# One of four weight sums per form pair made by an accumulating transfer inside SBUF

## The edit

GpSimd issues, for every form turn, a transfer from one block of slot 2 onto one block of slot 3 of `raw` that adds as it writes; it starts when both slots have landed. VectorE waits for that transfer and makes the other three sums, one of them now by a subtraction, from its result. GpSimd issues these transfers between its other tasks; in the last half they alternate with loads of rows for the final normalisation. Two orders beside it change as well: ScalarE's wait before it rounds the forms is the same in all turns, and at the first half's end of a down projection VectorE takes the remainders of slots 0 and 1 ahead of the additions of that half's results.

```diff
@@ -463,6 +463,13 @@
                 turn_loads(1, r + (first + n + 1 - FORMS_FROM), r)
             for r in ORDER[1][-2:]:
                 turn_loads(1, first + n + ORDER[1].index(r), r)
+
+        def column_sums(pool, l, h, r):
+
+            turn = TURN[f"down{l}"] + h * (KF // RING) + ORDER[h].index(r)
+            pool.wait_ge(raw_landed[2], turn * 32 + 32)
+            pool.wait_ge(raw_landed[3], turn * 32 + 32)
+            pool.dma_start(raw[:, 3, BANK:CE], raw[:, 2, BANK:CE], accum_op=ALU.add).then_inc(column_sum, 16)
 
         def load_rows(eng, n, columns):
 
@@ -888,15 +895,13 @@
         def forms_act(a, l, turn, r, i):
 
             splits(a, turn, [0, 1])
-            if r > FORMS_FROM + 1:
+            if i >= 2:
                 a.wait_ge(pair_done, i - 1)
-            elif i >= 2:
-                a.wait_ge(pair_done, i)
             g = 2 * r + 1
             a.wait_ge(ffn[l].lo, g + 2)
             nc.scalar.activation(forms_hi[:, r % 2], forms[:, 8 * g:8 * g + 7, :], ACT.Copy).then_inc(forms_rounded, 1)
             splits(a, turn, [2])
-            a.wait_ge(column_sum, i + 1)
+            a.wait_ge(column_sum, 16 * (i + 1))
             splits(a, turn, [3])
             if i >= 1:
                 a.wait_ge(pair_done, i)
@@ -915,11 +920,10 @@
             b21, b22, b11, b12 = raw[:, 2, 0:BANK], raw[:, 2, BANK:CE], raw[:, 3, 0:BANK], raw[:, 3, BANK:CE]
             if i >= 1:
                 v.wait_ge(sums_split, i)
-            nc.vector.tensor_tensor(sums[:, 0], b11, b12, ALU.add).then_inc(sums_made, 1)
-            nc.vector.tensor_tensor(b12, b12, b22, ALU.add).then_inc(column_sum, 1)
+            v.wait_ge(column_sum, 16 * (i + 1))
+            nc.vector.tensor_tensor(sums[:, 1], b11, b12, ALU.add).then_inc(sums_made, 1)
             v.wait_ge(sums_made, 3 * i + 1)
-            nc.vector.tensor_tensor(sums[:, 1], sums[:, 0], b22, ALU.add).then_inc(sums_made, 1)
-            v.wait_ge(sums_made, 3 * i + 2)
+            nc.vector.tensor_tensor(sums[:, 0], sums[:, 1], b22, ALU.subtract).then_inc(sums_made, 1)
             nc.vector.tensor_tensor(sums[:, 2], sums[:, 1], b21, ALU.add).then_inc(sums_made, 1)
             splits(v, turn, [2, 3])
             v.wait_ge(sums_rounded, i + 1)
@@ -1146,6 +1150,9 @@
                                             ALU.subtract).then_inc(lo_ready, 1)
             first_low(0, "up0")
             load_down_rows(pool, 0, "down0")
+            for h in range(2):
+                for r in range(FORMS_FROM, FORMS_TO):
+                    column_sums(pool, 0, h, r)
             first_low(1, "w_in")
             first = TURN["w_in"]
             pool.wait_ge(norms[1].lo, KD // 2 + 1)
@@ -1179,10 +1186,13 @@
                     w_in_lows(first + KD, (0, 1))
             first_low(2, "up1")
             load_down_rows(pool, 2, "down1")
+            for r in range(FORMS_FROM, FORMS_TO):
+                column_sums(pool, 1, 0, r)
             pool.wait_ge(res, 3 * 16)
             for i, v in enumerate((norm_g, norm_b)):
                 for c in range(4):
                     cols = slice(c * BANK, (c + 1) * BANK)
+                    column_sums(pool, 1, 1, FORMS_FROM + 4 * i + c)
                     pool.wait_ge(chunks_done, (TURN["down1"] + KF // RING + 1 + 4 * i + c) * RING)
                     pool.dma_start(rows[:, i, cols], broadcast_rows(v[1, 1:2, cols])).then_inc(rows_landed[3], 16)
 
@@ -1556,20 +1566,24 @@
                     if h == 0:
 
                         if n % 2 == 1:
+                            splits(v, turn, [0, 1])
                             v.wait_ge(res, 16 * n)
+                            for b in range(4):
+                                add(h, b)
+                                if b >= 2:
+                                    splits(v, turn, [b])
+                            return
                         add(h, 0)
                         add(h, 1)
-                        if n % 2 == 0:
-                            stat(v, s, h, 0)
-                            stat(v, s, h, 1)
+                        stat(v, s, h, 0)
+                        stat(v, s, h, 1)
                         splits(v, turn, [0])
                         add(h, 2)
                         splits(v, turn, [1])
                         add(h, 3)
                         splits(v, turn, [2])
-                        if n % 2 == 0:
-                            stat(v, s, h, 2)
-                            stat(v, s, h, 3)
+                        stat(v, s, h, 2)
+                        stat(v, s, h, 3)
                         splits(v, turn, [3])
                         return
 
```

## The computation

```python
def conv_ffn(h, w_up, dw, w_down):
    u = causal_depthwise_conv(h @ w_up, dw)
    gate, val = jnp.split(u, 2, axis=-1)
    return (jax.nn.silu(gate) * val) @ w_down

y = conv_ffn(x, ffn_w_up[i], ffn_dw[i], ffn_w_down[i])
x = layer_norm(ALPHA * x + y, norm_g[i, 1], norm_b[i, 1])
```

## Where the time went without the edit

| | before |
|---|---|
| measured time, median of 3 | 2034.39 us (2033.86 to 2034.51) |
| the profiled execution: time, span | 2033.88 us, 2032.1 us |
| TensorE (PE) busy | 2009.3 us, 99% |
| VectorE (DVE) busy | 1608.4 us, 79% |
| ScalarE (ACT) busy | 1060.2 us, 52% |
| GpSimd (POOL) busy | 219.1 us, 11% |
| 830 to 848 us (form turns): PE / DVE / ACT busy of 18.00 us | 18.00 / 17.00 / 11.56 us |

### Its profile

How to read it: one execution, slowest core, us unless ns; L and a number is a source line. 1 busy time by engine, 2 the same in 40 slices (tenths; PEclk the granted TensorE clock), 3 DMA queues, 4 the chain that set the end, 5 groups by cost and what they waited for, 6 DMA issues and landing times.

```text
span 2032.1 us, 35559 instructions
## 1 busy us (share of the span) xinstructions
PE 2009.3 (99%) x11344; PEld 1729.1 (85%) x11344; DVE 1608.4 (79%) x2519; ACT 1060.2 (52%) x1379; POOL 219.1 (11%) x140
## 2 busy tenths in 40 slices
PE   9999999999999999999999999999999999999997
PEld 8877888888888888878899988888888888888886
DVE  5477677677777769989899998677777777789998
ACT  4455464444444445656666665544444444446564
POOL 1000000000000000000199950000000000000001
PEclk9999999999999999999999999999999999999999
DMA  8534546655665666656466656555665666566674
GB/s 265 190 128 133 189 153 194 199 186 179 201 188 176 196 196 229 208 185 207 149 186 185 180 176 199 171 184 181 200 192 176 193 198 185 181 233 202 204 225 158
DMA packets 346699, 384.00 MB, mean 189 GB/s; under 512 B 23248, under 2 KB 269568, under 8 KB 345810
## 3 DMA queue, kind: packets, MB, share of 16 engines
q1 hardware_dynamic: 344320, 373.12, 58.5%
q0 software_dynamic: 1712, 7.34, 1.2%
q10 hardware_dynamic: 576, 2.36, 0.3%
HBM read 380.24 MB, written 2.10 MB: 188 GB/s over the span
## 4 chain that ended last, share of the span: by engine, by line
PE 95%; DVE 3%; ACT 1%; issue 1%; DMA 0%; POOL 0%; ACTq 0%; POOLq 0%; DVEq 0%
PE ps L419 32%; PE ps L415 16%; PE ps L261 9%; PE ps L1945 9%; PE ps L262 8%; PE ps L263 8%; PE ps L315 3%; PE ps L317 3%; PE ps L316 3%; PE ps L276 1%; PE ps L278 1%; PE ps L277 1%; DVE w_lo L229 1%; PE ps L804 0%; PE ps L1846 0%
## 5 line engine op out<-in xcount | busy, mean ns | idle before, releaser
L224 ACT ACTIVATE w_hi<-raw 128x1024 fp32r<-128x1024 f32 x704 | 741.3, 1058 | 594.2 <-PE ps L419 265.8
L229 DVE TENSOR_TENSOR w_lo<-raw,w_hi 128x1024 fp32r<-128x1024 f32 x636 | 769.2, 1222 | 287.3 <-ACT w_hi L224 282.3
L419 PE MATMUL ps<-xT,w_hi 128*128 128x512 f32 x2800 | 960.7, 394 | 0.0
L415 PE MATMUL ps<-xT,w_lo 128*128 128x256 f32 x2800 | 749.7, 277 | 0.0
L419 PEld LDWEIGHTS ps<-xT,w_hi 128*128 128x128 f32 x2800 | 513.2, 188 | 107.2
L415 PEld LDWEIGHTS ps<-xT,w_lo 128*128 128x128 f32 x2800 | 525.9, 188 | 14.9
L261 PE MATMUL ps<-w_hi,hT 128*128 128x512 f32 x604 | 237.8, 394 | 0.8 <-DVE x L712 0.7
L262 PE MATMUL ps<-w_lo,hT 128*128 128x512 f32 x604 | 235.6, 390 | 0.0
L263 PE MATMUL ps<-w_hi,hT 128*128 128x512 f32 x604 | 235.3, 390 | 0.0
L1945 PE MATMUL ps<-xT,w_hi 128*128 128x256 f32 x1024 | 186.7, 284 | 1.6 <-DVE xT L834 1.4
L1945 PEld LDWEIGHTS ps<-xT,w_hi 128*128 128x128 f32 x1024 | 160.3, 192 | 2.6 <-DVE xT L834 2.1
(11 more groups left out here) (228 smaller groups left out, 2032.3 us busy)
## 6 DMA issues: line engine op xcount, KB each, us to landing
raw<-in_ffn_w_up_dram SPq DMA_DIRECT2D x704, 256.0 KB, 3.2
raw<-in_ffn_w_down_dram SPq DMA_DIRECT2D x352, 256.0 KB, 3.8
raw<-in_conv_w_in_dram SPq DMA_DIRECT2D x128, 256.0 KB, 3.1
raw<-in_attn_wq_dram SPq DMA_DIRECT2D x64, 256.0 KB, 3.3
raw<-in_attn_wo_dram SPq DMA_DIRECT2D x64, 256.0 KB, 3.3
raw<-in_conv_w_out_dram SPq DMA_DIRECT2D x64, 256.0 KB, 3.6
raw<-in_attn_wk_dram SPq DMA_DIRECT2D x16, 256.0 KB, 5.5
raw<-in_attn_wv_dram SPq DMA_DIRECT2D x16, 256.0 KB, 3.8
```

The costliest lines, as they stand in the source:

```text
L224: nc.scalar.activation(w_hi[:, slot, :], raw[:, slot, :], ACT.Copy).then_inc(hi_ready, 1)
L229: v.tensor_tensor(w_lo[:, slot, :], raw[:, slot, :], w_hi[:, slot, :].bitcast(F32), ALU.subtract).then_inc(lo_ready, 1)
L415: nc.tensor.matmul(ps[:, bank, 0:T], wl, xT[:, k, 0:T], start=False, stop=False, skip_group_check=True)
L419: mm = nc.tensor.matmul(ps[:, bank, :], wh, xT[:, k, :], start=(k == 0), stop=(k == KD - 1), skip_group_check=True)
```

## Timing with the edit

New time over old: 1.074, so slower.

The changed kernel takes 2186.06 us (median of 3 runs, 2181.28 to 2186.92) against 2034.39 us before: a ratio of 1.074, with a 95% interval of 1.0725 to 1.0754. It is slower by 152 us.

What follows compares the result with a forecast made beforehand. The prediction took the reload loop of 12.15 us to outlast TensorE's 10.30 us turn: 52 us in 28 repeats, plus 6 us late starts, less 12 us slack and 2 us gained, is 44 us: 2078 us, range 2040 to 2112 us.

Steps and rivals of the forecast that it cites:

- a loop of 12.15 us for a form turn: Slot 3's reload in the form turns: 1.85 us more than TensorE's turn, repeated 28 times, 52 us.
- the addition saved on VectorE: Form turns: about 0.63 us in each of 32 turns, off the path, giving back 2 us at most.
- The sums and remainders: In the reload loop: 1.9 us for VectorE's three sums, 2.35 us for the remainders of slots 2 and 3.
- The load, taken as 3.8 us: In the reload loop: slot 3's new load, from its start to its landing, 3.8 us.
- The transfer, taken as 4.1 us: In the reload loop: the adding transfer's landing, estimated from one GpSimd transfer of that size inside SBUF, 4.1 us.
- The doubt that I had named: The reload loop's latency: 2 us more or less, the main doubt behind the range 2040 to 2112 us.
- The slack and the late start: Each half: first turn about 1.5 us late, 6 us in all; slack of 3.0 us hides 12 us in all.

## Looking back

### Why the prediction was wrong

The prediction was 2078 us with a range of 2040 to 2112 us; the measured time is 2186 us. It went by a loop of 12.15 us for a form turn: 1.9 us of sums, 2.35 us of remainders, 3.8 us for the load and 4.1 us for the transfer, in 28 repeats (four halves of eight form turns). The direction and the mechanism were right; the terms of the load and of the transfer were each about 1.5 us too small.

**The main cause.** A slot of `raw` is loaded anew only when its remainder is made; the load must land before the adding transfer starts, the transfer must land before VectorE makes the sums, and VectorE's order puts the sums ahead of the remainders that release the next load. This closed loop took 15.44 us a turn in the first half of the changed kernel, where TensorE's own work took 10.30 us before. TensorE starts each form turn's products of the slot pair (form products, the lines from L315 on) with one on `w_hi`. These are the starts in the first half, for its first and its last form turn; the first two lines are of the kernel before, the others of the changed kernel:

```profile
799.41 0.39 PE L315 MATMUL ps<-w_hi,forms_hi 128*128 128x512 f32 x1
871.51 0.39 PE L315 MATMUL ps<-w_hi,forms_hi 128*128 128x512 f32 x1
...
802.86 0.77 PE L315 MATMUL ps<-w_hi,forms_hi 128*128 128x512 f32 x1 [3.06 <-DVE w_lo L229]
910.94 0.47 PE L315 MATMUL ps<-w_hi,forms_hi 128*128 128x512 f32 x1 [2.52 <-DVE w_lo L229]
```

The two lie 72.1 us apart before and 108.1 us in the changed kernel. In the other three halves it is 73.2, 72.8 and 72.8 us before, and 107.9, 107.0 and 105.9 us in the changed kernel: 138 of the 152 us lie in these 28 repeats.

With the transfer alone replaced by VectorE's addition the kernel took 2031.58 us. With 32 adding transfers of the same size at the same moments, onto a place for which nothing in the loop waits, it took 2032.91 us. So it is not the traffic but the wait that costs. With a plain copy in place of the adding transfer, which leaves the addition out but keeps the waits, it took 2156.09 us (one run). With two of the sums moved behind the remainders, so that the loop is shorter and the work of VectorE the same, it took 2139.6 us.

**That the addition saved on VectorE would give next to nothing: nothing speaks against it, but no run shows it alone.** TensorE waited 1.4 us for remainders at its form products in the whole span before, so there was little to win. The forecast took 2 us off for this and held one more to be possible from VectorE's new order at the end of a projection's first half. With VectorE's addition put back and the edits beside the transfer kept, the kernel was 2.5 us faster than the one before (2031.58 against 2034.09 us, ratio 0.9988, 0.9979 to 0.9998), so these 2.5 us are not the addition's. TensorE's 1.4 us of waits are gone there, and 2.4 us of the gain lie in the first form turns of the last three halves, where ScalarE's changed wait acts, an edit that the forecast had left out. No run parts it from VectorE's new order.

**The sums and remainders, 1.9 and 2.35 us: right.** In the chain of waits of the changed kernel they take 835.24 - 830.94 = 4.30 us together.

**The load, taken as 3.8 us: too small.** That is the median of one load from its issue to its landing. A slot is filled by two loads issued one after the other, and GpSimd has to see that they landed before it can issue its transfer. From the end of the second remainder to the start of the transfer the chain has seven stretches in the first half, of 5.06 to 5.61 us, 5.3 us on average: 0.33 us for the first issue, 4.1 us for the landing of the second load, 0.49 us for GpSimd, and small steps. The step that failed is that a median of one transfer was put in where the path has a pair of them and an answer behind it: 1.5 us too little, 42 us in 28 repeats.

**The transfer, taken as 4.1 us: too small.** The same seven turns show 4.61 to 6.57 us, 5.7 us on average, and the median of all 32 is 5.6 us: again 1.5 us too little, 42 us in all. The 4.1 us came from one plain transfer in an early stage of the kernel. A plain copy at the place of the adding transfer landed in 4.7 us, and the kernel took 2156 us; so some 0.9 us are the adding. The loads beside it cost more. In the first form turn of either second half no load was under way when the transfer was issued (the share of the DMA engines was 0.00 in the microsecond from 926.10 us on), and there the adding transfer landed in 3.5 us both times, the copy in 2.3 us both times. The first of these in the chain of the changed kernel:

```profile
926.09 3.52 DMA raw<-raw
```

In the other turns loads ran beside it. Here are six stretches of the changed kernel from the issue at 840.58 us to the landing (us; busy us and count of PE, PE's weight loads, DVE, ACT and POOL; granted clock; mean share of the DMA engines; GB/s):

```profile
840.60:841.60 1.00, 1.00 (x6) 0.84 (x5) 0.00 (x0) 0.00 (x0) 0.81 (x1) 1.00 0.77 203
841.60:842.60 1.00, 1.00 (x7) 0.81 (x6) 0.00 (x0) 0.00 (x0) 0.00 (x0) 1.00 0.67 223
842.60:843.60 1.00, 1.00 (x6) 0.84 (x5) 0.00 (x0) 0.00 (x0) 0.00 (x0) 1.00 1.05 336
843.60:844.60 1.00, 1.00 (x6) 0.65 (x4) 0.00 (x0) 0.00 (x0) 0.00 (x0) 1.00 1.08 250
844.60:845.60 1.00, 0.19 (x1) 0.00 (x0) 0.00 (x0) 0.00 (x0) 0.00 (x0) 1.00 0.47 92
845.60:847.10 1.50, 0.00 (x0) 0.00 (x0) 0.06 (x1) 0.16 (x1) 0.00 (x0) 1.00 0.05 8
```

VectorE had made the remainders of slots 0 and 1 at 836.8 to 839.2 us, which released their loads, and the DMA engines' share was 0.67 to 1.08 until 844.6 us. So about 2 us of the 5.6 go with the loads' traffic, by turns of the same kernel with and without it; no run changed the loads alone. The doubt that I had named, 2 us of latency, was too narrow for two terms that erred the same way, by 3.0 us together. And 2 us in 28 repeats are 56 us, which would have put the upper end of the range at 2134 us and not at 2112.

The Trainium skill, page "DMA: Bandwidth & Descriptors", section "Anatomy of one DMA — SWDGE (gpsimd) path", puts a transfer issued by GpSimd at about 2.0 us plus its bytes over 436 GB/s, which is 2.6 us for 256 KB as an estimate from that page. The traces come near it only where no load was under way, with 2.3 us for the plain copy; among the loads the copy took 4.7 us and the adding transfer 5.6 us, and these are what counts in the loop. With the page's figure in place of the 4.1 us the predicted loop would have been 10.65 us, and the predicted loss smaller still. The same page, section "SWDGE vs HWDGE vs iDMA", says that a transfer which accumulates can only be issued by GpSimd; every adding transfer in the runs here was.

**The slack and the late start: forecast to take 6 us off together; they added some 6 us.** The forecast started each half 1.5 us late and let 3.0 us of slack hide that and more, once in each half. In the first half the first sums came 5.82 us later than before (799.56 against 793.74 us) and TensorE's first form product 3.45 us later, so the slack hid 2.4 us. The slack was near its size; the start was much later. In the first half of the other projection TensorE started its form turns 2.4 us later, counted from the form turns before, and in the two second halves it was not late: 6 us in all.

**What the forecast had not counted: the clock behind the last wait.** Another 8 of the 152 us lie in the last form turn of each half, from its first form product to its last: 5.0 us before, and 6.7, 7.6, 6.7 and 6.9 us in the changed kernel. In the first half TensorE had waited 2.52 us for a remainder, and its next products ran at a lower granted clock. Three stretches of the changed kernel, columns as above:

```profile
903.00:910.90 7.90, 5.42 (x24) 4.13 (x22) 3.22 (x5) 2.20 (x2) 0.75 (x1) 1.00 0.42 116
910.90:914.70 3.80, 3.76 (x10) 2.96 (x11) 3.80 (x4) 2.27 (x4) 0.00 (x0) 0.56 0.64 198
914.70:917.60 2.90, 2.90 (x14) 2.37 (x13) 2.37 (x4) 1.56 (x2) 0.00 (x0) 0.99 0.69 231
```

Ahead of the wait the granted clock is 1.00 of 2.4 GHz. Behind it it is 0.56, most of the way to the lower level of 1.2 GHz, and the 10 products there fill 3.8 us; then 14 products fill 2.9 us. In the other three halves the granted clock behind the last wait was 0.50 to 0.56 too. Inside a half this costs nothing, though TensorE's busy time rose by 49 us in all: no product of TensorE stands in the chain from one turn's sums to the next. At the last form turn nothing hides it.

### What to carry to other kernels

Before work is moved from an engine to a transfer, look for the loop that the buffer's reuse closes: load, landing, work, release, next load. An engine with time to spare does not help when the new latency lies inside that loop; add up the loop with all its issues, landings and answers, and compare it with the pace of the engine that sets the time. For a transfer that stands in such a loop take its landing from rows of the same kind of transfer with the same neighbours on the DMA engines: a plain one from another stage came out 1.5 us too low here, and the same adding transfer landed 2 us sooner where no load ran. Outside the loop 32 such transfers cost 1.3 us together.

### What the hardware showed that I had not expected

A 256 KB transfer inside SBUF that GpSimd issues needed 4.7 us to land as a copy and 5.6 us when it adds as it writes, in the same place among weight loads; with no load under way at its issue it needed 2.3 and 3.5 us. Its issue took GpSimd 0.84 us when adding and 0.54 us as a copy. Between the landing of a load and the issue of the transfer that waited for it lay 0.49 us on GpSimd.
